# Seats per block for the first four experts of a mixture of experts: 64, 32, 64, 32 in place of 64 for all four

## The diff under test

The seats of the four blocks whose experts are fixed before the routing is known. All engines read this tuple: TensorE, VectorE, ScalarE and GpSimd for the shape of the block, and VectorE for which count of passes (`passes_wide` or `passes_narrow`) goes into `passes_at` for experts 0 to 3.

```diff
 KINDS = (64, 32, 64, 32)
-FIRST = (64, 64, 64, 64)
+FIRST = (64, 32, 64, 32)
 NARROW = 32
```

## The program it belongs to

```python
D_MODEL, N_EXPERTS, TOP_K, D_FF = 1024, 32, 4, 1024
def moe_ffn(h, w_router, b_router, w_gu, b_gu, w_down, b_down):   # h: 288 x 1024
    logits = h @ w_router + b_router
    top_val, top_e = lax.top_k(logits, TOP_K)
    gates = jax.nn.softmax(top_val, axis=-1)
    ...
    # for each expert e, over the tokens xi that chose it
    gate, up = jnp.split(xi @ w_gu[e] + b_gu[e], 2, axis=-1)
    gate = jnp.minimum(gate, 7.0)
    up = jnp.clip(up, -7.0, 7.0)
    y = ((up + 1.0) * gate * jax.nn.sigmoid(1.702 * gate)) @ w_down[e] + b_down[e]
    ...
    # each token's sum of gate * y over its four experts
```

## Baseline

| what | before |
|---|---|
| median time | 1457.7 us |
| the profiled execution's own time | 1458.69 us |
| its span | 1456.8 us |
| TensorE (PE) matmul busy | 1315.7 us, 90% of the span |
| VectorE (DVE) busy | 442.2 us, 30% |
| ScalarE (ACT), GpSimd (POOL) busy | 230.5 us each, 16% |
| mean traffic of the DMA engines | 332 GB/s |
| read from HBM | 476.35 MB |
| time from issue to landing of a 1 MB chunk (gate and up, first 12 slots) | 20.2 us |

### Its profile

The page is one execution under the profiler, slowest core; times in us unless marked ns, Lnnn a source line. Parts: engine busy times, 40 slices in busy tenths (PEclk is TensorE's granted clock), DMA queues, the critical chain, the costliest instruction groups (busy, mean ns, idle before and its releaser), DMA issues.

```text
span 1456.8 us, 22843 instructions
## 1 busy us (share of the span) xinstructions
PE 1315.7 (90%) x7958; PEld 631.6 (43%) x7958; DVE 442.2 (30%) x862; ACT 230.5 (16%) x537; POOL 230.5 (16%) x468
## 2 busy tenths in 40 slices
PE   7998788999889899999989999898999988899993
PEld 5787564776646233333333333322333333233331
DVE  1124543321452722232322322221222212222225
ACT  1125443121320210011010110100010100010102
POOL 2000000001011321122121121211121211121202
PEclk9999799999999899999999999999999999999997
DMA  9326247533488899999999999999999999999994
GB/s 293 119 91 209 84 151 283 177 116 116 149 290 349 345 376 419 421 420 421 421 421 401 387 422 420 421 421 421 393 393 421 421 420 421 421 373 412 422 420 183
DMA packets 101072, 483.17 MB, mean 332 GB/s; under 512 B 7978, under 2 KB 40930, under 8 KB 51618
## 3 DMA queue, kind: packets, MB, share of 16 engines
q1 hardware_dynamic: 98994, 475.30, 81.7%
q0 software_dynamic: 1952, 6.59, 1.3%
q10 hardware_dynamic: 48, 0.13, 0.0%
HBM read 476.35 MB, written 5.64 MB: 331 GB/s over the span
## 4 chain that ended last, share of the span: by engine, by line
PE 62%; SPq 16%; DMA 10%; DVE 5%; issue 4%; ACT 2%; POOL 0%; DVEq 0%; ACTq 0%; POOLq 0%
PE bank L1050 17%; PE bank L532 11%; SPq L1159 9%; PE bank L1087 7%; DMA area<-in_w_gu 5%; SPq L1161 5%; PE bank L1013 4%; PE bank L541 4%; PE bank L999 3%; PE bank L522 3%; PE bank L953 2%; DMA area<-in_w_down 2%; DMA ring<-in_w_gu 2%; PE bank L1091 2%; PE bank L1002 1%
## 5 line engine op out<-in xcount | busy, mean ns | idle before, releaser
L1050 PE MATMUL bank<-ring,area 128*32 128x256 f32 (+1 forms) x2304 | 314.8, 478 | 23.2 <-DMA ring<-in_w_gu 21.5
L2311 DVE TENSOR_TENSOR area<-area,bank 128x512 f32<-128x512 f32 (+1 forms) x180 | 114.3, 684 | 383.1 <-PE bank L999 380.5
L1050 PEld LDWEIGHTS bank<-ring,area 128*32 128x32 f32 (+1 forms) x2304 | 113.2, 122 | 207.3 <-issue 143.1
L1446 ACT ACTIVATE area<-bank 128x512 f32<-128x512 f32 (+4 forms) x295 | 120.5, 437 | 445.5 <-PE bank L1087 160.5
L1087 PE MATMUL bank<-ring,area 128*64 128x512 f32 x640 | 146.2, 597 | 14.7 <-issue 14.7
L532 PE MATMUL bank<-ring 128*128 128x288 f32 x512 | 130.0, 411 | 4.2 <-PE bank L532 3.4
L1050 PE MATMUL bank<-area 128*32 128x256 f32 (+1 forms) x832 | 114.4, 485 | 4.8 <-DMA area<-in_w_gu 4.5
L532 PEld LDWEIGHTS bank<-ring 128*128 128x128 f32 x512 | 97.4, 192 | 35.1 <-issue 7.9
L1013 PE MATMUL bank<-area 128*64 128x512 f32 (+1 forms) x432 | 108.2, 619 | 1.6 <-DVE area L2205 1.5
L1388 POOL COPY area<-area 96x64 bf16 x35 | 8.2, 235 | 640.8 <-PE bank L1069 640.6
L1765 ACT ACTIVATE area<-area 128x512 f32<-128x512 f32 (+1 forms) x35 | 19.1, 545 | 551.3 <-DVE area L2325 551.3
(11 more groups left out here) (255 smaller groups left out, 1161.1 us busy)
## 6 DMA issues: line engine op xcount, KB each, us to landing
ring<-in_w_gu SPq DMA_DIRECT2D x192, 1024.0 KB, 20.2
ring<-in_w_down SPq DMA_DIRECT2D x96, 1024.0 KB, 24.4
area<-in_w_gu SPq DMA_DIRECT2D x64, 1024.0 KB, 22.4
area<-in_w_down SPq DMA_DIRECT2D x32, 1024.0 KB, 16.3
ring<-in_w_in SPq DMA_DIRECT2D x12, 1024.0 KB, 9.0
ring<-in_w_mkv SPq DMA_DIRECT2D x8, 1024.0 KB, 10.5
ring<-in_cache_k SPq DMA_DIRECT2D x16, 512.0 KB, 5.1
ring<-in_cache_v SPq DMA_DIRECT2D x16, 512.0 KB, 5.6
```

What stands on the lines that cost most here:

```text
L1050: last = pe.matmul(bank[1 + j][kind * t:kind * t + kind, 0:width], xgT[:, k, 0:kind], w[:, D * j + width * t:D * j + width * t + width], s ...
L1446: return act.activation(out, in_, ACT.Copy, scale=scale)
L2311: dve.tensor_tensor(a, a, ps, ALU.add).then_inc(added, 1)
```

## Timing with the edit

The edit cost 1.5% of the run time.

The kernel with 64, 32, 64 and 32 seats took 1479.23 us (median; 1478.57 to 1481.14), the kernel before 1457.99 us (median of 4 runs, those of the table of before among them). The ratio is 1.0146, with a 95% interval of 1.0126 to 1.0167: slower by 21.2 us. The span of the profiled execution went from 1456.8 to 1479.3 us, by 22.5 us.

A forecast was written before the change was run, and what follows sets the result against it. The weight stream was taken as the bound, TensorE close behind. From about 1457.5 us, overflow adds 14 us (expert 1), 4 (expert 3 alone) or 22 (both), each overflowing with chance near one half; 1463 us, between 1455 and 1480, without a shown sum.

The forecast's parts named there:

- What bounds the stage: Expert stage: weight stream binds at 420 to 423 GB/s, TensorE close behind; 20 us saved on TensorE gives nothing, near 1457.5.
- The prices: Two narrow passes where tokens exceed 32: 14 us for expert 1 (19.5 less some 5 still queued), 22 us for both.
- the forecast's own subtraction: TensorE in the expert stage: 942 - 50 - 21 x 29.5 leaves about 19.5 us for a narrow pass, an estimate.
- The price of expert 3: Early expert stage: 4 us if expert 3 alone holds more than 32 tokens and takes two narrow passes.
- the token counts: Experts 1 and 3: each exceeds 32 tokens with chance near one half, as at least 14 of 28 later experts fit.
- the four cases: Experts 1 and 3: both fit, time near 1457.5; only expert 1 overflows, 14 us; only expert 3, 4 us; both, 22 us.
- The way to the other side: First second pass near 770 us: both fit, TensorE 20 us earlier has more slots free, spares most loss; 1454; faster 0.11.

The follow-up runs named there:

- all five cases: Narrow two-pass stretches: expert 1 alone narrow, expert 1 in the changed kernel, expert 3 alone, expert 3 in the changed kernel, expert 3 after one-pass expert 1; lacked 15.6, 15.2, 14.6, 8.0, 4.2 us.

## Looking back

### Why the prediction was right in its direction and low in its time

**The main cause.** Experts 1 and 3 hold more than 32 tokens. With 32 seats each goes through its weights twice, and in the first of the two passes no slot of the weight ring comes free. The loads, which set the time of the stage, stop: in the kernel after no chunk is issued from 521 to 540 us and from 589 to 608 us, and the stream lacks 15.2 us in expert 1 and 8.0 us in expert 3. This is shown by leaving the second passes out with the 32-seat blocks kept: 1454.2 us in place of 1479.2, with 1457.2 us for the kernel before timed beside it.

**What bounds the stage: right.** The forecast said that the weight stream binds, at 420 to 423 GB/s, and that time saved on TensorE would give nothing. With one narrow pass for each of the two experts TensorE's work fell by 21.6 us and the median by only 3.0 us; in the one traced execution, the longest of nine, the stage was 1.0 us longer than before. The page "DMA: Bandwidth & Descriptors" of the Trainium skill gives 435 GB/s as the fabric's ceiling (section Specifications) and says in "Where 436 GB/s comes from" that for transfers between HBM and SBUF the HBM side, about 358 GB/s, binds, which it takes as half of what a stack gives two cores. The trace is near the first: windows of 30 us held 420 to 423 GB/s, nearly all of it read from HBM, with one core at work. Where page and trace differ, the trace decides.

**The prices: right for expert 1 and for both.** Forecast were 14 us for a second pass of expert 1, from a first pass of 19.5 us less some 5 us of queue, and 22 us for both experts. Measured were 16.2 us with expert 1 alone narrow, and 21.2 us for the change. The sum took the right path with two sizes a little off. The narrow pass measured 18.8 us; with the measured 29.87 us for a wide pass in place of 29.5 the forecast's own subtraction gives 18.9. But the stretch in which nothing is issued is 19.4 us, the queue at its start was 6.1 us (the last four chunks with expert 1 alone narrow), and the stream needs 2 to 3 us more before it runs again, so it lacked 15.6 us in that kernel. For both experts the forecast gave no working of its 22 us; its parts measured 15.2 and 8.0 us.

**The price of expert 3: right only in one of its cases.** Forecast were 4 us for expert 3 when expert 1 fits its 32 seats: with expert 1 held to one pass and expert 3 in two the kernel took 3.7 us more than before (and 6.7 us more than with both held to one pass). With expert 1 left wide the same passes of expert 3 cost 13.1 us, so the price belongs to the length of the queue at that moment, not to the expert.

**The step that failed: the token counts.** The forecast of 1463 us stood between the cases, each of the two experts holding more than 32 tokens with a chance near one half, because at least 14 of the 28 later experts fit 32 seats. Both hold more, the dearest of the four cases. The point also lay under the forecast's own sum: with equal chances its four cases (0, 14, 4 and 22 us) have a mean of 10 us, which is 1468 us. And it left out that the mean count, 36 tokens, is above 32. The trace before had no row for the counts of experts 1 and 3: with 64 seats both take one pass, whether they hold 20 tokens or 60. The measured time lies inside the range of 1455 to 1480 us, by under 1 us, because the range was drawn to take that case in (1457.7 + 22 = 1479.7).

**The way to the other side: not as it was told.** It said that if both fit, the lead of TensorE would spare most of the later loss near 800 us, for 1454 us. With both held to one pass the median was 1454.2 us, but in the one trace the loss was not spared: 368 GB/s from 790 to 830 us against 371 before. That the number was met is luck as far as this shows. By then the two kernels are alike, since TensorE has caught up with the weights in the kernel without the lead too: from 740 to 770 us it was busy for 23.7 of 30 us, against 29.3 in the windows of 530 to 620 us. The 3.0 us are unexplained.

### What to carry to other kernels

A block that is passed over the same streamed weights twice holds all its buffers through the first pass. In the early stage its price was about the stretch without a free buffer (19.4 us in all five cases) plus 2 to 3 us, less the time that the last loads issued ahead of it took to land, and not the engine's extra work. Where the stream is the bound, give the blocks whose size is not known in advance the width that makes a second pass rare, above all early, before the engine has a lead: here 22 us of TensorE saved on two experts bought at most 3 us, and one expert that did not fit cost 13 to 16 us by itself. And before forecasting a change that depends on counts in the data, look for a row that shows the counts; if there is none, forecast by cases, and check the point against their mean.

### What was not expected of the hardware

- TensorE's own pace for a wide pass, 29.87 us, equals the stream's for an expert (12 chunks of 1.05 MB at 421 GB/s, 29.9 us). So in the kernel before a queue that is short at the start stays short: chunks issued near 515, 545, 575 and 635 us landed after 5.7, 7.3, 7.3 and 7.4 us, while the median over the kernel is 20.2 us. The stream looks saturated with a cushion of only some 5 us.
- Two losses of the same kind do not add: 16.2 us and 13.1 us alone, 21.2 us together.
- A wide pass of 30 us that frees no slot cost only 4.8 us of stream in the later stage, where the queue is long, and a narrow one of 19 us cost 15 us in the early stage.
- A narrow pass is 18.8 us, 63% of a wide one and not half. In the kernel after, from 485 to 640 us, its gate and up matmuls (512 records for four passes, 33.3 us) take 8.3 us of a pass, against 15.0 us for a wide one (180 records at 64 to a pass, 42.1 us). The page "TensorEngine Tiling (Array Packing)" of the Trainium skill lists, in "Available Configurations", four tiles of 128 x 32 where there are two of 128 x 64. By the number of tiles alone that would halve these matmuls; the trace gives 55%. The gather and the combine do not shrink: they keep 12 and 8 matmul records of some 0.6 us in either kind of pass (L1013 x456 and L999 x304 for 38 of each).
